# Blocks for differential and sparse queries, keys, latent values, merged rows and x: from TensorE transposes to VectorE and GpSimd

**Trace summary.** How to read it: one execution, slowest core, us unless ns; L and a number is a source line. 1 busy time by engine, 2 the same in 40 slices (tenths; PEclk the granted TensorE clock), 3 DMA queues, 4 the chain that set the end, 5 groups by cost and what they waited for, 6 DMA issues and landing times.

```text
span 2907.6 us, 35233 instructions
## 1 busy us (share of the span) xinstructions
PE 2899.2 (100%) x13164; PEld 2401.4 (83%) x13164; DVE 1777.4 (61%) x2187; ACT 1346.4 (46%) x1594; POOL 341.5 (12%) x553
## 2 busy tenths in 40 slices
PE   9999999999999999999999999999999999999999
PEld 7888888888888888888888888888888888888887
DVE  6587866576655555545575878655765555555554
ACT  5455554554444444444444455545544444444443
POOL 0000024000113313300000000240001223223000
PEclk9999999999999999999999999999999999999999
DMA  7666666765666666656666666666656666666655
GB/s 238 185 191 185 194 186 183 233 228 188 188 194 191 193 194 194 191 193 194 192 194 175 195 188 195 185 188 227 229 185 192 191 194 194 189 194 194 194 193 171
DMA packets 291289, 567.35 MB, mean 195 GB/s; under 512 B 18984, under 2 KB 24944, under 8 KB 291184
## 3 DMA queue, kind: packets, MB, share of 16 engines
q1 hardware_dynamic: 283888, 540.54, 61.1%
q10 hardware_dynamic: 7296, 25.44, 2.6%
HBM read 551.23 MB, written 14.68 MB: 195 GB/s over the span
## 4 chain that ended last, share of the span: by engine, by line
PE 98%; DVE 1%; ACT 0%; issue 0%; DMA 0%; SPq 0%; DVEq 0%; ACTq 0%
PE acc L406 63%; PE acc L411 31%; PE acc L453 1%; PE acc L444 1%; PE acc L451 1%; PE acc L459 0%; PE acc L464 0%; DVE w_lo L1193 0%; DMA w_raw<-in_w_in_dram 0%; DVE tmp L1193 0%; ACT w_hi L802 0%; PE acc L465 0%; DVE nat L1193 0%; DVE small L1193 0%; DVE arena L1193 0%
## 5 line engine op out<-in xcount | busy, mean ns | idle before, releaser
L1193 DVE TENSOR_TENSOR w_lo<-w_raw,w_hi 128x1024 fp32r<-128x1024 f32 x1024 | 1254.5, 1227 | 1075.9 <-ACT w_hi L802 1070.4
L802 ACT ACTIVATE w_hi<-w_raw 128x1024 fp32r<-128x1024 f32 x1024 | 1085.1, 1060 | 1515.2 <-PE acc L411 1486.1
L406 PE MATMUL acc<-w_hi,opa_hi 128*128 128x512 f32 (+1 forms) x2364 | 934.3, 395 | 0.7 <-ACT w_hi L802 0.7
L406 PE MATMUL acc<-w_hi,opa_lo 128*128 128x512 f32 (+1 forms) x2364 | 918.3, 388 | 0.0
L406 PE MATMUL acc<-w_hi,opb_hi 128*128 128x512 f32 x1728 | 673.4, 390 | 0.0
L406 PE MATMUL acc<-w_hi,opb_lo 128*128 128x512 f32 x1728 | 672.3, 389 | 0.0
L411 PE MATMUL acc<-w_lo,opa_hi 128*128 128x512 f32 (+1 forms) x2364 | 629.8, 388 | 1.7 <-DVE w_lo L1193 1.7
L406 PEld LDWEIGHTS acc<-w_hi,opa_hi 128*128 128x128 f32 x2364 | 444.0, 188 | 93.4 <-issue 6.5
L411 PEld LDWEIGHTS acc<-w_lo,opa_hi 128*128 128x128 f32 x2364 | 443.0, 188 | 93.3 <-DVE w_lo L1193 2.9
L406 PEld LDWEIGHTS acc<-w_hi,opa_lo 128*128 128x128 f32 x2364 | 444.3, 188 | 86.6
L411 PE MATMUL acc<-w_lo,opb_hi 128*128 128x512 f32 x1728 | 461.9, 389 | 0.0
(11 more groups left out here) (174 smaller groups left out, 1016.0 us busy)
## 6 DMA issues: line engine op xcount, KB each, us to landing
w_raw<-in_w_gate_up_dram SPq DMA_DIRECT2D x352, 512.0 KB, 4.5
w_raw<-in_w_in_dram SPq DMA_DIRECT2D x336, 512.0 KB, 3.6
w_raw<-in_w_down_dram SPq DMA_DIRECT2D x176, 512.0 KB, 4.6
w_raw<-in_w_branch_dram SPq DMA_DIRECT2D x64, 512.0 KB, 4.6
w_raw<-in_w_out_dram SPq DMA_DIRECT2D x64, 512.0 KB, 3.8
gate_store<-nat ACTq DMA_DIRECT2D x24, 512.0 KB, 4.0
arena<-gate_store ACTq DMA_DIRECT2D x24, 512.0 KB, 5.7
w_raw<-in_w_kv_b_dram SPq DMA_DIRECT2D x16, 512.0 KB, 3.7
```

The lines of the kernel that those rows point to most:

```text
L406: pe.matmul(bank(pair, t, width), op[j][:, kt + k, t * P:(t + 1) * P], w_hi[:, s, k, 0:width], start=(first and k == 0 and j == 0), stop=F ...
L802: return act.activation(out, in_, ACT.Copy, scale=scale)
L1193: return dve.tensor_tensor(out, a, b, op)
```

**Old kernel.**

- time, median of 3 runs: 2909.91 us (2909.63 to 2909.96)
- the profiled execution's own time: 2909.73 us
- its span in the trace: 2907.6 us
- TensorE (PE) busy: 2899.2 us, 13164 matmuls
- VectorE (DVE) busy: 1777.4 us
- ScalarE (ACT) busy: 1346.4 us
- GpSimd (POOL) busy: 341.5 us
- share of the chain that ended last: PE 98%, DVE 1%
- granted TensorE clock: 1.0 of full speed

**Computes.**

```
for l in range(DEPTH):                                   # DEPTH = 2
    h = rmsnorm(x)
    a_q, a_k, a_v, b_q, b_k, b_v, i_q, i_k, i_w, c_q, c_kv, c_kr, gates = split(h @ w_in)
    a_o = rmsnorm(differential_attention(a_q, a_k, a_v))         # 4 heads, two maps each
    b_o = sparse_attention(b_q, b_k, b_v, top 64 keys by an indexer on i_q, i_k, i_w)  # 4 heads
    kv  = rmsnorm(c_kv) @ w_kv_b                                 # latent values, rank 512
    c_o = latent_attention(c_q, kv, c_kr)                        # 8 heads
    merged = sig(g0) * (a_o @ w_a) + sig(g1) * (b_o @ w_b) + sig(g2) * (c_o @ w_c)
    x = x + merged @ w_out
    gate, up = split(rmsnorm(x) @ w_gate_up)
    x = x + (silu(gate) * up) @ w_down                           # 5632 wide
```

**Change tried.** TensorE no longer transposes the differential queries and keys (`a_t`), the sparse queries (`b_t`), the latent values (`ckv_cols`), the differential outputs (`ao_cols`), the first three of the four chunks of the merged rows, and the first three of the four chunks of x after the mixers. VectorE turns each of them in 32 x 32 blocks and GpSimd places the blocks; ScalarE and VectorE form hi and lo from the placed tile in SBUF. The splits of merged rows and x move from after unit 1 and 2 to after unit 5 and 6. TensorE waits for each chunk of 512 columns ahead of the first unit that uses it. Two Python loops take the place of rolled ones on ScalarE and VectorE, and in the first layer VectorE's second `w_lo` comes earlier and its squares of x later.

```diff
-        iq_t, bq_t, ik_t = part(1024, SEQ), part(2048, SEQ), part(1536, SEQ)
+        iq_t, ik_t = part(1024, SEQ), part(1536, SEQ)
+        bq_t = proj[:, :, BQ:BQ + 2 * SEQ]
+        bq_turned = part(0, NT * N).rearrange("p (q k t s) -> p q k t s", q=4, k=4, t=NT)
...
+        turned, placed = part(2048, NT * N), part(1024, NT * N).rearrange("p (k s) -> p k s", k=4)
+        ao_placed = arena[:, NT * GATES:NT * GATES + NT * N].rearrange("p (k s) -> p k s", k=4)
+        spare = arena[:, NT * GATES:].rearrange("p (a n) -> p a n", n=NT * N)
+        pre_turned, ak_turned = spare[:, 0], part(0, NT * N)
+        ckv_placed, aq_t, ak_t = [spare[:, a].rearrange("p (k s) -> p k s", k=4) for a in (1, 2, 3)]
...
+                pool.wait_ge(aq_rows, l + 1)
+                place(aq_t, pre_turned).then_inc(a_placed, 1)
+                pool.wait_ge(ckv_rows, l + 1)
+                place(ckv_placed, pre_turned).then_inc(ckv_t, 1)
+                pool.wait_ge(ak_rows, l + 1)
+                place(ak_t, ak_turned).then_inc(a_placed, 1)
+                pool.wait_ge(bq_rows, l + 1)
+                bq_cols = bq_t.rearrange("p a (m i s) -> p a m i s", i=4, s=32)
+                for q in range(4):
+                    for i in range(4):
+                        ins = pool.tensor_copy(bq_cols[32 * q:32 * q + 32, :, :, i],
+                                               bq_turned[32 * i:32 * i + 32, q].rearrange("p (a e) t s -> p a (e t) s", a=2))
+                ins.then_inc(b_placed, 1)
...
+                pool.wait_ge(ao_rows, l + 1)
+                place(ao_placed, tmp[:, :]).then_inc(ao_t, 1)
+                for j in range(NC - 1):
+                    pool.wait_ge(m_turned, l * (NC - 1) + j + 1)
+                    pool.wait_ge(m_lo, l * NC + j + 1)
+                    place(placed, turned).then_inc(m_placed, 1)
+                for j in range(NC - 1):
+                    pool.wait_ge(x_turned, l * (NC - 1) + j + 1)
+                    if j == 0:
+                        pool.wait_ge(m_lo, l * NC + NC)
+                    else:
+                        pool.wait_ge(x_lo, l * (2 * NC) + NC + j)
+                    place(placed, turned).then_inc(x_placed, 1)
...
-                        def ckv_cols():
-
-                            pe.wait_ge(act_emptied, l * ACT_GROUPS + (2 + PROJ1 + 2))
-                            pe.wait_ge(i_sb, h + e)
-                            rows_to_cols(4, proj[:, :, CKV:CKV + C_RANK]).then_inc(ckv_t, 1)
...
-                            if last:
-                                pe.wait_ge(ckv_lo, l + 1)
...
-                        whole(n, e * UB, opa, e, {4: pair_t, 5: pair_scores} | ({1: ckv_cols} if last else {}),
+                        whole(n, e * UB, opa, e, {4: pair_t, 5: pair_scores},
...
-                        def a_t():
-                            pe.wait_ge(A["staged"], l + 1)
-                            for m, at in enumerate((AQ, AK)):
-                                for t in range(NT):
-                                    mm = pe.transpose(acc[:, 4, m * SEQ + t * P:m * SEQ + (t + 1) * P],
-                                                      proj[:, t, at + (i * 2 + e) * P:at + (i * 2 + e + 1) * P],
-                                                      ident[:, :])
-                            mm.then_inc(A["qk_t"], 1)
-
                         def a_scores():
-                            pe.wait_ge(A["qk_sb"], h + (e + 1))
+                            if i + e == 0:
+                                pe.wait_ge(i_relu, (l + 1) * PROJ2)
+                            pe.wait_ge(a_placed, l * 2 + 2)
...
-                                scores(acc[:, 5 + m, 0:KEYS], [qk_n[r, 0:SEQ]], [qk_n[r, SEQ:2 * SEQ]],
+                                scores(acc[:, 5 + m, 0:KEYS], [aq_t[r, i * 2 + e]], [ak_t[r, i * 2 + e]],
...
-                        whole(n, e * UB, opa, e, {1: a_t, 2: a_scores, 5: a_p_t, 6: a_out})
+                        whole(n, e * UB, opa, e, {2: a_scores, 5: a_p_t, 6: a_out})
...
                     pe.wait_ge(act_emptied, l * ACT_GROUPS + (G_KV + j + 1))
+                    if j == 0:
+                        pe.wait_ge(ckv_lo, l + 1)
...
-                        def b_t():
-                            at = BQ + i * B_DIM
-                            for t in range(NT):
-                                mm = pe.transpose(acc[:, 5, t * P:(t + 1) * P], proj[:, t, at:at + B_DIM], ident[:, :])
-                            mm.then_inc(B["qk_t"], 1)
-
                         def b_scores():
-                            pe.wait_ge(B["qk_sb"], hb + 1)
-                            scores(acc[:, 5, 0:KEYS], [bq_t[:, :]], [bk_t[:, :]], B["scored"])
+                            pe.wait_ge(b_placed, l + 1)
+                            scores(acc[:, 5, 0:KEYS], [bq_t[:, i // 2, i % 2 * SEQ:(i % 2 + 1) * SEQ]], [bk_t[:, :]], B["scored"])
...
-                        after.update({4: b_t, 5: b_scores} if e == 0 else {4: b_p_t, 5: b_out})
+                        after.update({5: b_scores} if e == 0 else {4: b_p_t, 5: b_out})
...
-                def ao_cols():
-
-                    pe.wait_ge(ao_rows, l + 1)
-                    rows_to_cols(4, proj[:, :, 0:A_HEADS * A_V]).then_inc(ao_t, 1)
-
-                first_chunk = {2: ao_cols}
+                first_chunk = {}
                 branches(units(l, B_BR), 0, first_chunk)
...
-                    def merged_rolled():
-                        pe.wait_ge(m_rows, l * NC + j)
-                        pe.wait_ge(m_lo, l * NC + j)
-                        rows_to_cols(4, nat).then_inc(m_t, 1)
-
-                    branches(n, j, {1: merged_rolled})
+                    branches(n, j, {})
...
                     def need_m(m):
...
-                    def next_x():
-                        if j == 1:
-                            pe.wait_ge(m_lo, l * NC + NC + 1)
-                        x_cols(j - 1)
-
-                    whole(units(l, B_OUT + j), 0, opa, j % 2, {1: last_merged} if j == 0 else {1: next_x}, N, need_m)
+                        if j == 0 and m % 2 == 0:
+                            pe.wait_ge(m_lo, l * NC + m // 2 + 2)
+
+                    whole(units(l, B_OUT + j), 0, opa, j % 2, {1: last_merged} if j == 0 else {}, N, need_m)
...
                 def need_ff(m):
-                    if m == 0:
-                        pe.wait_ge(x_lo, l * (2 * NC) + (2 * NC - 1))
-                    if m == 6:
-                        pe.wait_ge(x_lo, l * (2 * NC) + 2 * NC)
+                    if m % 2 == 0:
+                        pe.wait_ge(x_lo, l * (2 * NC) + NC + m // 2 + 1)
...
-                            split_hi(l + 1, ckv_t, opb[0][:, 0:4], 4, gnow[:, 2 * KT:2 * KT + 4], ckv_hi)
+                            act.wait_ge(ckv_t, l + 1)
+                            for k in range(4):
+                                ins = copy(opb[0][:, k], ckv_placed[:, k], gnow[:, 2 * KT + k:2 * KT + k + 1])
+                            ins.then_inc(ckv_hi, 1)
...
+                                ({5: ckv_split} if i * 2 + e == PROJ2 - 1 else {}))
...
-                        def a_qk_sb(n):
-                            act.wait_ge(A["qk_t"], h + (e + 1))
-                            copy(qk_n, acc[:, 4, :]).then_inc(A["qk_sb"], 1)
-
...
-                def merged_hi(value, j):
-                    split_hi(value, m_t, opa[0][:, ds(j * 4, 4)], 4, None, m_hi)
+                def merged_hi(j):
+                    if j == NC - 1:
+                        split_hi(l + 1, m_t, opa[0][:, 4 * j:4 * j + 4], 4, None, m_hi)
+                    else:
+                        act.wait_ge(m_placed, l * (NC - 1) + j + 1)
+                        copy(opa[0][:, 4 * j:4 * j + 4], placed).then_inc(m_hi, 1)
...
-                    split_hi(l + 1, ao_t, opb[0][:, 0:4], 4, None, ao_hi)
+                    act.wait_ge(ao_t, l + 1)
+                    copy(opb[0][:, 0:4], ao_placed).then_inc(ao_hi, 1)
...
-                    through(n, nq, 0, {1: lambda n: merged_hi(l * NC + j, j - 1), 2: open_and_load,
+                    through(n, nq, 0, {5: lambda n: merged_hi(j - 1), 2: open_and_load,
...
                 def x_hi_of(j):
-                    split_hi(l * (2 * NC) + (NC + j + 1), x_t, opb[0][:, 4 * j:4 * j + 4], 4,
-                             gnow[:, KT + 4 * j:KT + 4 * j + 4], x_hi)
+                    gain = gnow[:, KT + 4 * j:KT + 4 * j + 4]
+                    if j == NC - 1:
+                        split_hi((l + 1) * (NC + 1), x_t, opb[0][:, 4 * j:4 * j + 4], 4, gain, x_hi)
+                        return
+                    act.wait_ge(x_placed, l * (NC - 1) + j + 1)
+                    for k in range(4):
+                        ins = copy(opb[0][:, 4 * j + k], placed[:, k], gain[:, k:k + 1])
+                    ins.then_inc(x_hi, 1)
...
-                    through(n, nq, 0, {1: (lambda n: merged_hi(l * NC + NC, NC - 1)) if j == 0 else
-                                       (lambda n: x_hi_of(j - 1))})
```

(148 more changed lines are left out.)

1 line of the change is left out of this document (removed).

**Outcome.** New time over old: 0.9929, so faster.

The kernel after takes 2889.14 us (median of 4 runs, 2888.88 to 2889.30) against 2909.77 us before in the same session: 20.6 us less, ratio 0.9929 with a 95% interval of 0.9917 to 0.9941. The profiled execution took 2889.1 us, its span in the trace is 2887.1 us (2907.6 before), and TensorE's granted clock is 1.0 of full speed as before. TensorE has 12988 matmuls instead of 13164, so 176 are gone. GpSimd's busy time grew from 341.5 to 587.2 us, VectorE's from 1777.4 to 1816.3 us.

What follows compares the result with a forecast made beforehand. TensorE was taken to bound the kernel everywhere, its chain holding 98% of the span; 20.3 us for removed transposes plus 1.2 us of waiting, 21.5 us less in all, gave 2888.4 us, between 2885 and 2896.

Steps and rivals of the forecast that it cites:

- 16 groups of eight at 0.89, 8 of four at 0.49 and 8 pairs at an estimated 0.27 us: Transposes leaving TensorE's queue over two layers, priced by the longer step between units: 20.3 us saved in all.
- The work added lies beside TensorE: Added work runs off TensorE: a turn takes 1.25 us on VectorE, a placing 11.0 us on GpSimd; no stop expected.
- the margin of a merged chunk: Merge, turn and placing take about 15 us; ScalarE asks some 16 us on, after unit 5 of the next block.
- the units that stand ready ahead of TensorE: Four more units ready in the ring when ScalarE asks for the placed tile, so no stop was expected.
- Three more turns per layer fit: VectorE, fullest at 80% in the indexer part of each layer, was said to have room for three more turns there.
- the indexer stretch: The part of each layer where the prediction saw VectorE fullest, at 80%.
- The 1.2 us for old waits: Saving added for less waiting: merged rows transposed right after they are formed, and the second low part at the start.
- the sum of 21.5 us: Whole predicted saving: 20.3 us for transposes removed from TensorE plus 1.2 us of waiting.
- The rival, late placings at 3 us each: Late placings hold back next weights; 12 merged and x placings each stop TensorE 3 us: 2924 us; chance of slower 0.03.

**Why the prediction was right.**

It named 2888.4 us, and 2889.14 us were measured.

**The main cause: TensorE is the limit, and 176 of its transposes went.** The prediction priced a transpose by how much it lengthened the step from one unit to the next, and not by its own record of 0.27 us, and came to 20.3 us for 16 groups of eight at 0.89, 8 of four at 0.49 and 8 pairs at an estimated 0.27 us. The steps of the kernel after give 20.3 us, with 0.48 us for four and 0.25 us for a pair; of the 20.6 us measured, this is all but 0.3. By the records' 0.27 us it would have been 176 x 0.272 = 47.9 us, more than twice too much: the records of neighbouring transposes overlap (eight of them fit into 1.03 us), and what counts is how much later the next matmul starts. Two runs show that the transposes themselves cost this. The kernel before with all but one transpose of each group left out, and no new work anywhere, took 15.3 us less. The kernel after with 12 idle groups of eight put back took 9.3 us more; each of the 12 steps grew by 0.89 to 0.91 us, 10.8 us in all, of which 1.7 us came back where a wait vanished. What else the change did, below, came out even.

**"The work added lies beside TensorE" was right to within 3.4 us.** VectorE got 22 turns of 32 x 32 blocks, GpSimd 22 placings of 16 copies each, and TensorE's steps from unit to unit show five new waits that sum to 3.4 us. The prediction saw the margin of a merged chunk as ample: placed after about 15 us, asked for after some 16 us. In the trace ScalarE does wait, 2.5 us at the longest and 14.2 us over six placings; four of the six are absorbed by the units that stand ready ahead of TensorE, as the prediction had said, but what follows the third merged chunk in each layer is the last merge, and there the delay goes on through ScalarE's next high part and VectorE's merge to TensorE, 1.0 us per layer. With half the copies of that one placing left out ScalarE did not wait, TensorE's step there was 0.85 us shorter in each layer, and the kernel took 1.6 us less. Both sides of the margin were too rosy. Counted from the start of the merge of the chunk's last branch, the rows stood placed after 16.2 us and not 15, because the placing took 12.35 us against 11.0 us from the mean of the SwiGLU placings; and ScalarE asked for them after 13.8 us and not 16, which is the larger part.

**"Three more turns per layer fit" in VectorE's fullest stretch was not quite so.** In the kernel after VectorE is busy for 88.8 of the 100 us from 200 to 300 us, against 80.4 before. The prediction called this the indexer stretch, but the differential heads begin at about 235 us, and there the trouble was:

```profile
core 0: us, PE busy (x) PEld busy (x) DVE busy (x) ACT busy (x) POOL busy (x), PEclk, DMA share, GB/s
200.00:300.00 100.00, 99.62 (x469) 80.08 (x468) 88.77 (x154) 51.35 (x80) 31.61 (x48) 1.00 0.63 188
```

TensorE lost 0.58 us in the first layer and 0.60 in the second ahead of the second head's probabilities. No turn stands in that head ahead of its softmax (that of the sparse queries comes after it), but 1.1 us of memsets do, which the change had moved there from the first head; moved on behind the head's block, they let that wait vanish and another of 0.78 us appear in the next head. So in either place 1.1 us more of VectorE's work was enough to make TensorE wait.

**The 1.2 us for old waits was too little, and made up for it.** Two waits for the first merged chunk went (1.2 us), and the reordered start of the first layer gave 2.2 us by itself: with the old start put back those steps took 2.2 us more, and the kernel 2.7 us. So 3.4 us of old waits went and 3.4 us of new ones came; the sum of 21.5 us was 0.9 us too high because the prediction had counted only the old ones, at a third of their size, and none of the new. That the two cancel is luck: nothing in the prediction ties one to the other. By these sizes the change would have saved about 17 us with the new waits alone, and about 24 us with only the old ones gone.

**The rival, late placings at 3 us each, did not come about.** It supposed a stop of TensorE at each of the 12 merged and x placings; two of the 12 stopped it, for 1 us.

The Trainium skill, "VectorE: DVE Perf Modes", section "Rules for kernel authors", advises TensorE for a transpose of 128 x 128 where PSUM will do as its destination. The measurement decides here: with TensorE as the limit and VectorE at 61%, turning 32 x 32 blocks and moving them with GpSimd was worth 20.6 us with the reordered start in it, though a group of eight that costs TensorE 0.9 us costs the other two 1.25 and about 10 to 13 us.

**What to carry to other kernels.**

On an engine that never stops, price an instruction by the difference of two steps, one with it and one without; its own record can be more than twice that. Work may go to an engine that is ten times slower at it, if whoever asks for the result does so a whole block later; look for the one consumer that has no such distance, here the last merge of a layer. Where the helpers run only a few units ahead, each saving on the limiting engine brings it nearer to them, so look for the first wait that it will now meet; here such waits took back 3.4 us.

**What the runs showed of the hardware.**

GpSimd's copies come in two lengths. This is one line's instructions by tile, with shortest, median and longest in ns, in the kernel after:

```profile
L386 POOL COPY arena<-tmp x384: 390/396/1450, 544.0 to 2660.4; 32x256 f32<-32x256 f32 x192
L386 POOL COPY small<-small x192: 390/396/1483, 579.5 to 2159.0; 32x256 f32<-32x256 f32 x192
```

Half of them take 0.39 us, and the longest 1.48 us, about 1.1 us more, near the 1.23 us of one of VectorE's low parts. VectorE pays as well: while the third merged chunk of the first layer was placed, six low parts took 1.33 us each, against 1.23 us over the whole kernel.

Which length a copy gets goes with what VectorE is doing. These are lines of GpSimd's and VectorE's timelines in that same placing, first beside low parts, then beside the merge of a branch, whose first input lies in PSUM:

```profile
624.83 2.63 POOL L386 COPY small<-small 32x256 f32<-32x256 f32 x2
624.45 2.75 DVE L1195 TENSOR_TENSOR w_lo<-w_raw,w_hi 128x1024 fp32r<-128x1024 f32 x2
...
630.58 1.27 POOL L386 COPY small<-small 32x256 f32<-32x256 f32 x3
630.78 1.23 DVE L1195 TENSOR_TENSOR nat<-acc,arena 128x1024 f32<-128x1024 f32 x1 [1.37 <-ACT arena L1076]
```

Two copies took 2.63 us beside the low parts and three took 1.27 us beside the merge. Over the whole trace, each of the 238 placing copies that took over 0.8 us (of 800) began while VectorE ran an instruction with two inputs in SBUF, and all 30 that began beside one with an input in PSUM took 0.4 us. Without such holds a placing would be 16 x 0.42 = 6.8 us, an estimate from the three copies in 1.27 us, instead of 12.35 us. The Trainium skill, "SBUF — State Buffer", section "Who interferes with whom", says that a VectorE instruction with two inputs in SBUF contends with a GpSimd instruction that reads SBUF. The lengths in this trace agree with it.

One wait of TensorE differs between the traces, of which there is one for each kernel: the step ahead of the third branch of the first chunk in the first layer was 2.72 us in the kernel after and in one of its variants, and 3.05, 3.17 and 3.61 us in the other three. Where it was 3.61 us, ScalarE had stood 2.49 us for a gate that comes back from memory, against 1.42 us in the kernel after, and the split of the differential outputs stands behind that in its list. Why the gate came later there was not tried.
